# Order of value products and transposes in a pipelined attention

## The edit

In the odd steps from 5 on, the value products of heads `s - 5` and `s - 4` are issued ahead of the transposes of head `s - 3`. Nothing else changes.

```diff
                     if s in extras:
                         extras[s]()
+                    if s >= 5 and s % 2:
+                        values(s - 4)
                     if 0 <= s - 3 < len(jobs):
                         transposed(s - 3)
-                    if s >= 5 and s % 2:
-                        values(s - 4)
```

## The program it belongs to

```python
p = masked_softmax(q @ k.T * scale, mask)     # 256 x 256 per head
o_head = (gate *) p @ v                       # gate in the jobs "slc" and "win"
mixed = concatenate(heads) @ w_out            # first and third mixer
x = norm(x + mixed); x = x + experts(x)
```

## Where the time went without the edit

| | |
|---|---|
| time, median of 3 (lowest to highest) | 1173.65 us (1173.05 to 1174.49) |
| the profiled execution: its time, its span | 1174.55 us, 1172.7 us |
| PE busy | 1079.9 us (92%) |
| DVE busy, ACT busy | 333.1 us (28%), 227.7 us (19%) |
| attention of the first mixer, 71 to 142 us: PE, DVE, ACT busy, DMA share | 66.35, 44.73, 35.18 us, 0.61 |
| attention of the third mixer, 676 to 694 us: PE, DVE, ACT busy, DMA share | 15.67, 11.74, 8.30 us, 0.14 |

### One profiled run, no edit

The page is one execution under the profiler, slowest core; times in us unless marked ns, Lnnn a source line. Parts: engine busy times, 40 slices in busy tenths (PEclk is TensorE's granted clock), DMA queues, the critical chain, the costliest instruction groups (busy, mean ns, idle before and its releaser), DMA issues.

```text
span 1172.7 us, 15584 instructions
## 1 busy us (share of the span) xinstructions
PE 1079.9 (92%) x6382; PEld 537.1 (46%) x6382; DVE 333.1 (28%) x995; ACT 227.7 (19%) x517; POOL 1.0 (0%) x6
## 2 busy tenths in 40 slices
PE   9998999999999999999999999977977888789995
PEld 5555455554787545554465545422422242224231
DVE  1576463114013445113332756100100010001002
ACT  2145341111024422111131332100100010001011
POOL 0000000000000000000000000000000000000000
PEclk9999999999999999999999999999998999899998
DMA  9885478978833358995843348999999999999995
GB/s 315 180 234 239 155 274 347 422 310 292 331 110 129 117 203 340 421 421 185 308 155 144 103 185 325 409 430 428 427 426 427 429 428 429 428 428 428 420 423 215
DMA packets 84148, 364.10 MB, mean 310 GB/s; under 512 B 22866, under 2 KB 28276, under 8 KB 60660
## 3 DMA queue, kind: packets, MB, share of 16 engines
q1 hardware_dynamic: 83284, 363.04, 78.8%
q10 hardware_dynamic: 800, 0.17, 0.1%
HBM read 362.14 MB, written 1.05 MB: 310 GB/s over the span
## 4 chain that ended last, share of the span: by engine, by line
PE 71%; DMA 21%; DVE 5%; ACT 2%; issue 1%; SPq 1%; DVEq 0%; ACTq 0%
DMA weights<-in_expert_w_down_dram 17%; PE bank L1402 13%; PE bank L957 8%; PE bank L979 7%; PE bank L1511 5%; PE bank L1463 4%; PE bank L944 4%; PE bank L1448 4%; PE bank L1611 3%; PE bank L969 2%; DMA weights<-in_expert_w_up_dram 2%; PE bank L921 2%; PE bank L1334 2%; PE bank L932 2%; DMA weights<-in_expert_w_gate_dram 1%; PE bank L1337 1%
## 5 line engine op out<-in xcount | busy, mean ns | idle before, releaser
L1402 PE MATMUL bank<-weights,projected 128*32 128x512 f32 (+1 forms) x1504 | 283.1, 532 | 33.1 <-DMA weights<-in_expert_w_gate_dram 18.9
L1402 PEld LDWEIGHTS bank<-weights,projected 128*32 128x32 f32 (+1 forms) x1504 | 98.4, 120 | 204.3 <-issue 175.3
L957 PE MATMUL bank<-weights,x_transposed 128*128 128x512 f32 x256 | 117.1, 600 | 0.9 <-ACT heads_transposed L2003 0.9
L979 PE MATMUL bank<-weights,mixed 128*128 128x512 f32 x192 | 89.7, 604 | 1.6 <-DVE mixed L2637 1.0
L1463 PE MATMUL bank<-weights,work 128*32 128x512 f32 x464 | 60.4, 655 | 26.3 <-DMA weights<-in_expert_w_down_dram 21.9
L957 PEld LDWEIGHTS bank<-weights,x_transposed 128*128 128x128 f32 x256 | 46.1, 190 | 50.3 <-issue 48.4
L2133 ACT ACTIVATE work<-bank 128x512 f32<-128x512 f32 (+1 forms) x32 | 19.0, 595 | 229.7 <-PE bank L1463 189.8
L1611 PE MATMUL bank<-work,heads_transposed 128*128 128x512 f32 x120 | 55.8, 605 | 4.8 <-ACT work L2133 4.8
L2904 DVE TENSOR_TENSOR work<-work,bank 64x512 f32<-64x512 f32 (+1 forms) x22 | 15.0, 682 | 159.0 <-PE bank L1402 157.3
L2812 DVE COPY work<-bank 64x512 f32<-64x512 f32 (+1 forms) x30 | 20.7, 690 | 121.1 <-PE bank L1463 79.2
L979 PEld LDWEIGHTS bank<-weights,mixed 128*128 128x128 f32 x192 | 33.9, 190 | 36.2 <-issue 33.6
(11 more groups left out here) (388 smaller groups left out, 1242.6 us busy)
## 6 DMA issues: line engine op xcount, KB each, us to landing
weights<-in_expert_w_gate_dram SPq DMA_DIRECT2D x28, 2048.0 KB, 17.2
weights<-in_expert_w_up_dram SPq DMA_DIRECT2D x28, 2048.0 KB, 17.7
weights<-in_expert_w_down_dram SPq DMA_DIRECT2D x24, 2048.0 KB, 20.3
weights<-in_moe_w_down_dram SPq DMA_DIRECT2D x16, 2048.0 KB, 14.8
weights<-in_moe_w_gate_dram SPq DMA_DIRECT2D x14, 2048.0 KB, 12.9
weights<-in_moe_w_up_dram SPq DMA_DIRECT2D x12, 2048.0 KB, 15.3
weights<-in_sb_w_in_dram SPq DMA_DIRECT2D x6, 2048.0 KB, 19.3
weights<-in_w_in_dram SPq DMA_DIRECT2D x6, 2048.0 KB, 14.8
```

What stands on the lines that cost most here:

```text
L957: i = mm(BANK[6 + t][:, :], XT[:, kt, t * P:(t + 1) * P], w[:, kt, :], start=kt == 0, stop=kt == KT - 1)
L979: i = mm(BANK[bank][:, :], mixT[:, kt, t * P:(t + 1) * P], w[:, kt, :], start=kt == 0, stop=kt == KT - 1)
L1402: i = mm(b[n_slots * c:n_slots * (c + 1), e * F:(e + 1) * F], x[:, kt, q * n_slots:(q + 1) * n_slots], extra_weights(c, kt) if outside els ...
```

## Expected

TensorE was taken to bound the attention of both mixers. 1.35 us (third mixer) plus 0.33 us (first mixer's step 5), with queued copies about 1.8 us, gave 1175.4 us, slower by 0.15%; range 1174.0 to 1176.7 us.

## Timing with the edit

The kernel needs nearly the same time, 0.18% more.

| | before | after |
|---|---|---|
| time, median (lowest to highest), 22 runs each | 1173.32 us (1171.45 to 1175.4) | 1175.6 us (1173.9 to 1176.96) |
| ratio, 95% interval | | 1.0018, 1.0011 to 1.0024 (1.3 to 2.8 us slower) |

The profiled execution after took 1175.8 us, its span is 1174.0 us, with PE busy for 1078.2, DVE for 333.1 and ACT for 228.6 us. By the ratio the kernel became 2.1 us slower; 1175.4 us was forecast, with 1174.0 to 1176.7 us as the range.

The account below looks back on a forecast made before the run.

Parts of the forecast that it names:

- The third mixer: Third mixer, steps 5, 7, 9: ScalarE copy's wait stands empty, transposes follow the values; 3 x 0.45 = 1.35 us, up to 1.5.
- The 0.15 us at the top: Third mixer, the last of the three steps: two heads' copies queue on ScalarE, so 0.45 to 0.6 us there.
- The first mixer's step 5: First mixer, step 5: transposes come out of the values' 0.37 us wait for ScalarE and add 0.33 us.
- The prediction's opening statement: Attention of both mixers: TensorE bounds the kernel; the chain of waits runs through its products, leaving only for short waits.
- The first mixer's other steps: First mixer, most odd steps, with filler ahead: two blocks of a busy TensorE only change places, for nothing.
- Step 11: First mixer, step 11, without filler: the next scores wait for VectorE there, so nothing was counted.
- the prediction's sum: Whole kernel: 1.35 + 0.33 us, with the queued copies about 1.8 us slower, to 1175.4 us.
- The way to clearly slower: First mixer's steps 7, 9, 11: copies late too, 0.33 us each, giving 1176.5 us; slower by over 0.2% had 0.24.

## Afterwards

### Why the prediction was right, and where its sum was not

**The main cause.** The kernel became 2.1 us slower (1.3 to 2.8 us). TensorE lost 1.5 us in the attention of each of the two mixers (the first with 24 heads, the third with 8), with the same products, and both times because of where the transposes stand. In the third mixer they left a wait in which they cost nothing: with values first there alone, the stretch of its value products took 13.41 us and not 11.94 us. In the first mixer, for the larger part, they were put between two blocks that use TensorE's array in other shapes: with values first there alone, its stretch took 68.75 us and not 67.23 us.

**The third mixer: right, but for a small term.** The prediction said that the next head's transposes lie inside the wait of the value products for ScalarE's copy, that the wait would stay and stand empty, and that the transposes would cost 3 x 0.45 = 1.35 us behind the values, up to 1.5 us. It was 1.47 us. Three waits grew from 0.34 to 0.78 us, which is 1.32 us. The 0.15 us at the top were meant for two heads' copies that queue on ScalarE at the end; that wait grew by 0.05 us alone (0.78 to 0.83 us). What came instead is one change of array shape more: in the first of the three steps the transposes stand between the values and the scores and take 0.59 us and not 0.45 us. When output projection was put into the emptied waits in the same order, the mixer's end came back (17.04 us from the third block of scores to the next weights' request, 18.79 us without it, 17.33 us before). So the emptied wait is shown to be the cause, and not a later copy or the order itself.

**The first mixer's step 5: right.** (A step is one pass of the loop in the diff.) The value part waits 0.37 us for ScalarE there, with transposes just ahead of it, and the forecast was that these come out of the wait and add 0.33 us. With values first in the first mixer alone, that wait measured 0.70 us. The prediction's opening statement, that the chain of waits leaves TensorE only for short waits, does not hold here, though the 0.33 us does not need it: in the kernel before the chain runs through VectorE and ScalarE from 70.4 to 78.6 us, up to this value part.

**The first mixer's other steps: the step that failed.** Where a step has filler (projections that need no wait) ahead of the transposes, the prediction let two blocks of a busy TensorE "only change places, for nothing". That holds only where the number of changes of shape stays. Here the transposes (128x128) moved from behind the filler (128x128) to between the values (128x64) and the scores (64x128), and the shape changes four times and not three from one odd step's filler to the next step's transposes. This stretch took 4.91 us and not 4.76 us, without any wait. In the eight odd steps with filler that scores follow (5, 7, 9, 13, 15, 17, 19, 21), 0.15 us each is about 1.2 us; with step 5's 0.33 us that gives about 1.5 us, and the mixer's stretch grew by 1.52 us. So the term that was put at 0.33 us measured 1.5 us. Two observations bear the shapes out. In step 23 filler and not scores follows the transposes, the shape changes as often as before, and the new order cost nothing: 5.04 us to the next values, 5.09 us before. And when the odd transposes were held until the next scores were out, the number of changes was again that of before, the stretch took 4.71 us, and the mixer was 1.7 us shorter than with values first there alone, although the transposes were still later. The traces show the first weight load of the transposes unhidden in the new place; whether the 0.15 us is that load alone or also an emptying of the array was not separated.

**Step 11: right to count nothing.** This step has no filler. The wait for ScalarE ahead of its values grew from 1.36 to 1.69 us, and the wait of the next scores for VectorE shrank from 0.85 to 0.38 us.

**How the sum still met the time.** The two stretches add up to 3.0 us, the prediction's sum was 1.8 us, and the kernel was 2.1 us slower. That 1.8 is so near to 2.1 is in part luck: 1.2 us of the first mixer were left out, and not all of the 3.0 us shows in the time. Up to the request of the expert weights behind the third mixer nearly all of it arrives: with values first in the first mixer alone the third mixer's third block of scores came 1.43 us later than in a trace whose first mixer is that of before, and with values first in the third mixer alone the request came 1.44 us later than before. From that request to the end of the span, the eight traces take 479.2 to 481.0 us, in no order of the delay that they bring along, so a single trace cannot show what the rest of the kernel takes up. Known delays of 5.2 us, put into one mixer at a time, gave 4.6 us (2.9 to 6.2) and 4.8 us (3.2 to 6.5), so most of a delay reaches the end. Whether a part of the 3.0 us is taken up there is open: the upper end of the time's interval is 0.2 us below it.

**The way to clearly slower did not happen.** It was that copies come late at the first mixer's steps 7, 9 and 11 too, 0.33 us each: steps 7 and 9 show no wait in the traces, and step 11 gave its wait back.

### What to carry to other kernels

Work that stands inside a wait for another engine is free only there: before reordering two blocks, look at which of them fills the wait, and if the order is wanted anyway, put something else into the wait. On TensorE, count the changes of array shape between neighbouring blocks (here 128x128, 128x64, 64x128), and keep blocks of one shape together; one change more per odd step cost 0.15 us here, on a busy engine and without a wait in the trace. Where an effect is 0.1% of the kernel, compare the length of the stretch that was changed, and use the whole time only to ask whether the stretch matters.

### What was not expected of the hardware

One profiled execution of the kernel before and one after differ by a dip of TensorE's granted clock that does not come from the change: the kernel with filler ahead of the values in the third mixer, whose first mixer is that of before, has it as well. The granted clock is the PEclk column, third from the end, of these rows (stretch, us, busy us of the engines, PEclk, DMA share, GB/s), first of the kernel before, then after:

```profile
70.00:75.00 5.00, 5.00 (x27) 2.70 (x26) 4.38 (x16) 1.78 (x6) 0.00 (x0) 1.00 1.04 332
```

```profile
70.00:75.00 5.00, 5.00 (x17) 2.35 (x15) 4.36 (x16) 1.40 (x5) 0.00 (x0) 0.66 1.04 331
```

A mean of 0.66 is a mix of the two levels, 2.4 and 1.2 GHz. Six filler products took 4.54 us there in place of 2.84 us, right behind a block of 32 products of 15 columns each (1.96 us). The kernel before had a dip of the same mean, 0.66, at 570 to 575 us. Of the eight traces two have the first dip alone, two the second alone, one both and three neither of them; all eight have more of them behind 775 us. What a dip costs depends on its place. In the kernel before the third mixer's third block of scores starts at 674.52 us, and at 672.83 us in a trace without a dip up to there: the second dip cost 1.69 us. In the kernel after it starts at 674.91 us, and at 674.26 us in the kernel with values first in the first mixer alone, without a dip: the first dip cost 0.65 us of its 1.70 us, since a wait behind it went away (0.70 us ahead of step 5's values without the dip, none with it). So at the third mixer's start the kernel after was only 0.39 us late against before in these two traces, and the place of the dips decides what such a single comparison seems to say.
